# Forgetting attention's decays as a transfer with GpSimd adding the mask; the first product's units by k tile, the last one's by token block

## The chip, the cores and the metric

The kernel runs on one core of a Trainium2 chip. The metric is the time of one execution on the device in microseconds (us), as the median of several runs. The engines are named as the profile names them: PE is TensorE's matmul (PEld its weight load), DVE is VectorE, ACT is ScalarE, POOL is GpSimd, SP is SyncE, which here does nothing but issue transfers. All of them have their own queue of instructions, which they work off in order, and wait for each other by semaphores.

## What is computed

Two transformer blocks, one after the other, on a single sequence of 256 tokens with 1024 features, all in float32. The change touches the first product of the first block, the forgetting attention of the second block, and the very end.

```python
# first block: h = rmsnorm(x); proj = h @ w_in; its first 512 columns are gla's keys and queries
proj = h @ w_in[l]

def forgetting_attention(q, k, v, f_logit):          # 8 heads of 64, 256 tokens, f_logit [1, 256, 8]
    c = jnp.cumsum(jax.nn.log_sigmoid(f_logit), axis=1).transpose(0, 2, 1)
    ...
        sc = jnp.einsum('bhqd,bkhd->bhqk', qi, k) + ci[..., None] - c[:, :, None, :]
        mask = (start + jnp.arange(FOX_Q_BLOCK))[:, None] >= kpos[None, :]
        p = masked_softmax(sc, mask)
        return jnp.einsum('bhqk,bkhd->bqhd', p, v)

# the end of the second block
x = x + 0.5 * swiglu(rmsnorm_2(x, ffn2_norm), ffn2_w_gate, ffn2_w_up, ffn2_w_down)
return rmsnorm_2(x, final_norm)
```

A row of the softmax does not change when a constant is added to it, so the kernel leaves out `ci` and needs only minus c of the key, the same for all queries, and the mask.

## The kernel before

**Products by units.** Every weight matrix is cut into units of 128 x 1024 numbers (512 KB), in the order of use. For a unit `u`, SP fetches it into `raw[u % 4]` (`fetch`), ACT rounds it to the upper part `whi` (`split`, L1276), DVE subtracts to get the lower part `wlo` (L1615), and PE multiplies: three matmuls for each tile, upper by upper, lower by upper, upper by lower. SP fetches unit u + 4 when `wlo` of unit u is done. Both splits of unit u + 2 stand ahead of unit u's matmuls in the plan (`AHEAD = 2`).

**The plan.** `order()` yields one list of steps (split, unit, end of a product, "do", and "step" of a running task), and each engine runs through the same list and takes what concerns it (`run`). So a task such as `fox` is spread over the units of the products around it, one step after each unit, and its number of steps stands in `STEPS`. In this list the units `qk` (0 to 3) come first. Then `gv`, `g1`, "late_constants" and the tasks of the first mixer. In the second block: `qf`, `gf`, then the tasks `gf_tokens` and `decay`, the products `vf` and `kf` (4 units each), the task `fox`, `kv` (2 units), the task `cmp`, and `qn` (4 units), `ksw`, `vsw`.

**The start.** SP issues xT in four quarters with the first four units between them, then x, and then the constants `wg2`, `msk` and `cst`; ACT's queue issues `cols` and the identity `ident` (a part of `cst`). PE has 20 matmuls of ones to do first (`begin`, L1237).

**Forgetting attention.** `decay` on ACT and DVE computes c for 8 heads x 256 keys in `fx[0:8, 2, :]`. PE brings it to all 128 queries by a matmul of 8 rows with `sel`, a table with -1 in row h for head h (`decay` in `fox`, L1053), and then adds the scores to the same bank (L1049). DVE takes the bank, adds the mask from `cst` and takes the row peak in one instruction per head (`peaks`, L1911). The scores go in three steps: (0,0) for the first 128 queries and 128 keys of all heads, then (1,0) and (1,1) for the second 128 queries and 256 keys, four heads each. Between them stand units of `kv` and `qn`. `cst`'s scan mask is read by DVE early in the first mixer (`m_bcum`, L1792).

**The end.** `f2dn1` has 11 units, all added to two banks, one per block of 128 tokens. After the last unit DVE adds both to x (`out_sum`, L1751), ACT squares and sums (L1301), DVE adds the sums (L2170), POOL takes the power -1/2 (L2220, L2223), DVE polishes it in four small steps (L1639 to L1645), ACT and DVE scale each a half of the columns (L1575, L2175), and SP stores block by block (L2411).

## Time and profile before

| what | value |
|---|---|
| median of 3 runs | 1110.6 us (1110.48 to 1112.31) |
| the profiled execution, its own time | 1114.51 us |
| its span from first to last instruction | 1112.6 us |
| mean granted TensorE clock | 0.995 |
| PE busy | 1095.9 us, 98% of the span |
| DVE / ACT / POOL busy | 717.7 / 555.1 / 23.7 us |
| transfers | 210 MB, mean 189 GB/s |

The profiled execution took 1.9 us beyond its span, and 3.9 us more than the median of the runs. Times in rows are microseconds from the start of the span. In a row of the timeline the first number is the start, the second the length of the instruction or of the merged group (xN); in brackets stands how long the engine had been idle before it, and what released it. Matmuls overlap in the pipeline, so their lengths add up to more than the time they take. A matmul of plain float32 (L1053, L1237) counts as two in the trace.

### The profile page before, as it was taken

To read this page: it belongs to the slowest core of one execution; us is meant where nothing else is said; L and a number is where in the kernel's file an instruction comes from. 1 tells how busy PE (TensorE), PEld (TensorE's weight loads), DVE (VectorE), ACT (ScalarE), POOL (GpSimd) and SP (SyncE) were. 2 spreads that over 40 slices of the span, in tenths; PEclk is the share of its full clock that TensorE was granted. 3 is DMA by queue.
4 is the path that set the end of the run, shared out by engine and by line. 5 is a ranking of instruction groups with operands and counts; after the bars stand their busy time and mean duration, and the time that the engine had idled before them with its cause. 6 is when DMAs were issued, how large, how long until landed. Compare 5 with 4: busy or idle time off the path is not lost.

```text
span 1112.6 us, 18221 instructions
## 1 busy us (share of the span) xinstructions
PE 1095.9 (98%) x7562; PEld 987.2 (89%) x7562; DVE 717.7 (65%) x1074; ACT 555.1 (50%) x836; POOL 23.7 (2%) x43
## 2 busy tenths in 40 slices
PE   8999999999999999999999999999999999999996
PEld 8898878889999988899998899887788989999985
DVE  4687765877666655656566555667676657666653
ACT  5543574646444544544344446546745446445442
POOL 0000500000000000000000000000000000000000
PEclk9999999999999999999999999999999999999998
DMA  7654545655666665666676568333365445665661
GB/s 270 201 176 147 186 171 182 230 197 172 191 206 186 218 204 169 208 247 209 237 261 213 179 193 296 124 107 122 121 239 171 151 131 191 191 203 186 206 200 57
DMA packets 63245, 210.00 MB, mean 189 GB/s; under 512 B 7387, under 2 KB 14731, under 8 KB 62268
## 3 DMA queue, kind: packets, MB, share of 16 engines
q1 hardware_dynamic: 62876, 208.75, 56.6%
q8 instruction: 60, 0.98, 0.4%
q14 instruction: 21, 0.17, 0.1%
q10 hardware_dynamic: 288, 0.10, 0.0%
HBM read 205.39 MB, written 5.26 MB: 189 GB/s over the span
## 4 chain that ended last, share of the span: by engine, by line
PE 85%; DVE 6%; ACT 4%; DMA 3%; issue 1%; POOL 0%; SPq 0%; DVEq 0%; POOLq 0%; ACTq 0%
PE ps L847 13%; PE ps L850 13%; PE ps L849 13%; PE ps L839 12%; PE ps L841 12%; PE ps L840 12%; DMA raw<-in_wflat 3%; DVE wlo L1615 1%; PE ps L868 1%; ACT whi L1276 1%; PE ps L1004 1%; PE ps L915 1%; ACT m_Pb L1426 1%; PE ps L990 1%; PE ps L1200 1%
## 5 line engine op out<-in xcount | busy, mean ns | idle before, releaser
L847 PE MATMUL ps<-hT_hi,whi_b 128*128 128x256 f32 x1376 | 382.7, 278 | 1.5 <-DVE wlo_b L1615 1.5
L849 PE MATMUL ps<-hT_hi,wlo_b 128*128 128x256 f32 x1376 | 380.1, 276 | 0.0
L850 PE MATMUL ps<-hT_lo,whi_b 128*128 128x256 f32 x1376 | 380.1, 276 | 0.0
L1615 DVE TENSOR_TENSOR wlo<-raw,whi 128x1024 fp32r<-128x1024 f32 x176 | 215.3, 1239 | 114.9 <-ACT whi L1276 114.2
L1615 DVE TENSOR_TENSOR wlo_b<-raw,whi_b 128x1024 fp32r<-128x1024 f32 (+1 forms) x182 | 217.0, 1211 | 106.8 <-ACT whi_b L1276 106.5
L847 PEld LDWEIGHTS ps<-hT_hi,whi_b 128*128 128x128 f32 x1376 | 258.3, 188 | 5.1 <-issue 3.5
L849 PEld LDWEIGHTS ps<-hT_hi,wlo_b 128*128 128x128 f32 x1376 | 258.3, 188 | 0.3
L850 PEld LDWEIGHTS ps<-hT_lo,whi_b 128*128 128x128 f32 x1376 | 258.3, 188 | 0.0
L1276 ACT ACTIVATE whi<-raw 128x1024 fp32r<-128x1024 f32 x176 | 181.8, 1057 | 111.2 <-PE ps L841 89.8
L1276 ACT ACTIVATE whi_b<-raw 128x1024 fp32r<-128x1024 f32 (+1 forms) x182 | 182.7, 1042 | 34.4 <-PE ps L841 16.8
L839 PE MATMUL ps<-whi,hT_hi 128*128 128x512 f32 (+1 forms) x256 | 102.5, 400 | 2.3 <-DVE wlo L1615 2.3
L839 PE MATMUL ps<-whi,f_hid_hi 128*128 128x512 f32 x264 | 102.8, 389 | 0.0
L840 PE MATMUL ps<-wlo,f_hid_hi 128*128 128x512 f32 x264 | 102.7, 389 | 0.0
L841 PE MATMUL ps<-whi,f_hid_lo 128*128 128x512 f32 x264 | 102.7, 389 | 0.0
L841 PE MATMUL ps<-whi,hT_lo 128*128 128x512 f32 (+1 forms) x256 | 98.8, 386 | 0.0
L840 PE MATMUL ps<-wlo,hT_hi 128*128 128x512 f32 (+1 forms) x256 | 98.8, 386 | 0.0
L1346 ACT ACTIVATE f_sg<-f_sg 128x512 f32<-128x512 f32 x33 | 20.9, 633 | 124.2 <-DVE f_sg L1762 124.2
L839 PEld LDWEIGHTS ps<-whi,hT_hi 128*128 128x128 f32 x256 | 48.4, 189 | 15.6 <-issue 3.5
L839 PEld LDWEIGHTS ps<-whi,f_hid_hi 128*128 128x128 f32 x264 | 49.6, 188 | 10.2
L841 PEld LDWEIGHTS ps<-whi,f_hid_lo 128*128 128x128 f32 x264 | 49.5, 188 | 10.3
L840 PEld LDWEIGHTS ps<-wlo,f_hid_hi 128*128 128x128 f32 x264 | 49.5, 188 | 10.2
L841 PEld LDWEIGHTS ps<-whi,hT_lo 128*128 128x128 f32 x256 | 48.5, 189 | 9.9
(324 smaller groups left out, 1261.7 us busy)
## 6 DMA issues: line engine op xcount, KB each, us to landing
raw<-in_wflat SPq DMA_DIRECT2D x356, 512.0 KB, 3.8
wide<-scratch SPq DMA_DIRECT2D x1, 2048.0 KB, 10.4
m_w<-in_cmp_k_w SPq DMA_DIRECT2D x4, 512.0 KB, 6.4
m_w<-in_cmp_v_w SPq DMA_DIRECT2D x4, 512.0 KB, 6.2
m_alibi<-in_c_alibi SPq DMA_DIRECT2D x1, 1536.0 KB, 7.3
m_xT<-in_xT SPq DMA_DIRECT2D x4, 256.0 KB, 7.1
x<-in_x SPq DMA_DIRECT2D x2, 512.0 KB, 10.3
m_memT<-in_memT SPq DMA_DIRECT2D x1, 1024.0 KB, 5.7
```

Source lines behind the costliest of these rows:

```text
L839: e.matmul(o, xh, hi[:, k, :], start=first and k == 0, stop=False)
L840: e.matmul(o, xh, lo[:, k, :], start=False, stop=False)
L841: r = e.matmul(o, xl, hi[:, k, :], start=False, stop=last and k == kt - 1)
L847: e.matmul(o, hi[:, k, c], xs.h(k0 + k), start=first and k == 0 and f % 2 == 0, stop=False, skip_group_check=True)
L849: e.matmul(o, lo[:, k, c], xs.h(k0 + k), start=False, stop=False, skip_group_check=True)
L850: r = e.matmul(o, hi[:, k, c], xs.l(k0 + k), start=False, stop=last and k == kt - 1, skip_group_check=True)
L868: r = e.transpose(s[:, 256 * i + 128 * t:256 * i + 128 * t + 128], src(t)[:, 128 * (f + i):128 * (f + i) + 128], ident)
L915: r = e.matmul(ss[par][:, 128 * i:128 * i + 128], kk, qq, start=True, stop=True)
L990: r = e.transpose(s[:, 128 * i:128 * i + 128], Ps[qb][:, h, 128 * k:128 * k + 128], ident)
L1276: e.activation(slot(whi, u)[:, 0:k * n], raw[u % NRAW][:, 0:k * n], ACT.Copy).then_inc(*w_hi.did(u))
L1346: e.activation(b, b, ACT.Silu).then_inc(*silu.did(i, c))
L1615: e.tensor_tensor(slot(wlo, u)[:, 0:k * n], r, h.bitcast(F32), ALU.subtract).then_inc(*w_lo.did(u))
```

## The change

Three things change, and each stands alone.

1. **Start.** The units 0 to 3 are split on ACT and DVE in two pieces of 512 columns (one k tile each, `pieces`), unit 0 arrives by two transfers, and PE works k tile by k tile over the four feature tiles instead of feature tile by feature tile. `ident` moves from ACT's queue to SP's, behind `wg2`. `cst` and `msk` move from the start to "late_constants", ahead of the three loads that stood there.
2. **Forgetting attention.** `sel` and its load are gone, and so are the matmuls with it. DVE takes the logs with the other sign, so that its running sum is minus c. SP stores the 8 x 256 sums to DRAM (`decays`), waits for that, and loads them back repeated on 128 partitions (`dec`, 128 x 2048). POOL adds the causal mask of 128 x 128 to both 128 x 128 blocks that need it, for all heads (`dec0` and the second half of `dec`), and DVE adds `dec0` or `dec` in `peaks` in place of the mask.
3. **End.** The last two units of `f2dn1` are worked off by token block: first both units for tokens 0 to 127, then both for tokens 128 to 255, with a signal between. What follows goes block by block, with an own root for each, and the columns 512 to 1023 are first multiplied by the weight row and then by the root. The output leaves in three transfers, one of them from ACT's queue.

In the diff the first `decay` with a `+` is GpSimd's, the second SyncE's; then follow the core of `last_units` on TensorE and the body of `end` on VectorE.

```diff
-            for name, out, in_ in (("cols", cols[:, :], io["cols"]), ("ident", cst[:, 0:128], io["c_cst"][:, 0:128])):
-                e.dma_start(out, in_).then_inc(land[name].sem, 16)
+            e.dma_start(cols[:, :], io["cols"]).then_inc(land["cols"].sem, 16)
...
             def late_constants():
+                load("cst", cst[:, 128:C_ALL], io["c_cst"][:, 128:C_ALL])
+                load("msk", msk[:, :, :].rearrange("p l t -> p (l t)"), io["c_masks"])
                 load("gnw", gnw[:, :], bcast(io["gla_norm"], 128))
...
+                if u < NFIRST:
+                    for k in range(kt):
+                        q.wait_ge(*xs.ready(k0 + k))
+                        q.wait_ge(*w_lo.at(u, k))
+                        for f in range(n // 128):
...
             def fox():
                 def score(o, h, qb, L):
...
-                def decay(o, h, L, first):
-                    e.matmul(o, sel[0:8, h, :], fx[0:8, 2, 0:L], start=first, stop=False, skip_group_check=True)
...
+            def decay():
+
+                for _ in range(2):
+                    yield
+                q.wait_ge(*land["dec"].at())
+                mask = cst[:, C_CM:C_CM + 128].unsqueeze(1).to_broadcast([128, 8, 128])
+                e.tensor_tensor(dec0[:, :, :], dec[:, :, 0:128], mask, ALU.add)
+                e.tensor_tensor(dec[:, :, 128:256], dec[:, :, 128:256], mask, ALU.add).then_inc(*fox_g.did("biases"))
+                yield
...
+            def decay():
+                yield
+                q.wait_ge(*fox_v.at("decay"))
+                load("decays", decays, fx[0:8, 2, :])
+                yield
                 q.wait_ge(*used.at(ends["f1dn1"]))
-                load("sel", sel[0:8, :, :], io["c_sel"].rearrange("k (h i) -> k h i", h=8))
+                q.wait_ge(*land["decays"].at())
+                load("dec", dec[:, :, :].rearrange("p h k -> p (h k)"), bcast(decays, 8 * T))
+                yield
...
+                r = of(u, k0, 0)
+                if j == last:
+                    r.then_inc(*half_done.did())
+                    of(u - 1, k0 - kt, 1).then_inc(*used.did(u - 1))
+                    of(u, k0, 1).then_inc(*used.did(u))
...
+                added(0)     
+                weighed(0)
+                sum_of_squares(0)
+                added(1)
+                rstd(small("all", 1, "end", "r", 0), 1, "all", "end", 0)
+                sum_of_squares(1)
+                weighed(1)
+                scaled(0)
+                rstd(small("all", 1, "end", "r", 1), 1, "all", "end", 1)
+                scaled(1)
```

On SP's queue at the start of the program, this stood before (`raw_52` to `raw_55` are the four buffers of units; a row with x2 stands for two):

```order
L2304 DMA raw_55<-in_wflat 128x1024
L2298 DMA x<-in_x 128x1024 x2
L2298 DMA m_wg_98<-in_gla_w_g 16x256
L2298 DMA m_msk<-in_c_masks 128x1024
L2298 DMA cst<-in_c_cst 128x705
L2304 DMA raw_52<-in_wflat 128x1024 [waits weights_lower]
```

and now there stands:

```order
L2378 DMA raw_55<-in_wflat 128x1024
L2372 DMA x<-in_x 128x1024 x2
L2372 DMA m_wg_98<-in_gla_w_g 16x256
L2372 DMA cst<-in_c_cst 128x128
L2378 DMA raw_52<-in_wflat 128x1024 [waits weights_lower]
```

So unit 4 (the last row) has 128 x 1024 bytes and 128 x 705 float32 less ahead of it, and 128 x 128 float32 more.

On SP's queue around the products `vf` and `kf`, before (`m_w_142` is the second compression weight; the rows `raw_54`, `raw_55`, `raw_52` at the end are the two units of `kv` and the first of `qn`):

```order
L2304 DMA raw_53<-in_wflat 128x1024 [waits weights_lower]
L2298 DMA m_w_142<-in_cmp_v_w_2 128x4x256
L2304 DMA raw_54<-in_wflat 128x1024 [waits weights_lower]
L2298 DMA m_w_142<-in_cmp_v_w_2 128x4x256
L2304 DMA raw_55<-in_wflat 128x1024 [waits weights_lower]
L2304 DMA raw_52<-in_wflat 128x1024 [waits weights_lower]
```

and now:

```order
L2378 DMA raw_53<-in_wflat 128x1024 [waits weights_lower]
L2372 DMA m_w_142<-in_cmp_v_w_2 128x4x256
L2372 DMA decays<-m_fx 8x256 [waits fox_decay]
L2378 DMA raw_54<-in_wflat 128x1024 [waits weights_lower]
L2372 DMA m_w_142<-in_cmp_v_w_2 128x4x256
L2372 DMA m_dec<-decays 128x2048 [waits l_decays,unit_multiplied]
L2378 DMA raw_55<-in_wflat 128x1024 [waits weights_lower]
L2378 DMA raw_52<-in_wflat 128x1024 [waits weights_lower]
```

So the store and the repeated load stand ahead of units that PE needs soon, and SP waits in between for the store to land.

On DVE's queue at the end of the program, before:

```order
L1751 SCALAR_TENSOR_TENSOR x<-ps,x 128x512 [waits unit_multiplied]
L1751 SCALAR_TENSOR_TENSOR x<-ps,x 128x512
L2170 TENSOR_TENSOR sm<-sm 128x2 [waits squares]
L1639 TENSOR_TENSOR sm<-sm 128x2 [waits root_var]
L1641 TENSOR_TENSOR sm<-sm 128x2 [waits root_polish]
L1643 TENSOR_SCALAR sm<-sm 128x2 [waits root_polish]
L1645 TENSOR_TENSOR sm<-sm 128x2 [waits root_polish]
L2175 SCALAR_TENSOR_TENSOR f_xe<-x,sm,row 128x512 [waits root]
L2175 SCALAR_TENSOR_TENSOR f_xe<-x,sm,row 128x512
```

and now, from the first addition on:

```order
L2210 SCALAR_TENSOR_TENSOR x<-ps,x 128x512 [waits last_product_first_tokens]
L2216 TENSOR_TENSOR f_xe<-x,row 128x512 [waits unit_multiplied,bank0_out]
L2221 TENSOR_TENSOR sm<-sm 128x1 [waits squares]
L2210 SCALAR_TENSOR_TENSOR x<-ps,x 128x512 [waits unit_multiplied]
L1677 TENSOR_TENSOR sm<-sm 128x1 [waits root_var]
...
L2221 TENSOR_TENSOR sm<-sm 128x1 [waits squares]
L2216 TENSOR_TENSOR f_xe<-x,row 128x512 [waits bank1_out]
L2227 TENSOR_SCALAR f_xe<-f_xe,sm 128x512 [waits end_products,root]
L1677 TENSOR_TENSOR sm<-sm 128x1 [waits root_var]
...
L2227 TENSOR_SCALAR f_xe<-f_xe,sm 128x512 [waits end_products,root]
```

So the first block's work stands ahead of the second block's addition, and DVE's list has twice four small steps in place of four.

## Rows read from the trace of the kernel before

**Rows 1.** The page's part 1: busy time of each engine.

```profile
PE 1095.9 (98%) x7562; PEld 987.2 (89%) x7562; DVE 717.7 (65%) x1074; ACT 555.1 (50%) x836; POOL 23.7 (2%) x43
```

**Rows 2.** Sums by stretch: busy PE, PEld, DVE, ACT, POOL; clock, DMA share, GB/s.

```profile
15.00:20.00 5.00, 5.00 (x47) 5.00 (x46) 0.82 (x1) 1.45 (x4) 0.00 (x0) 1.00 1.01 397
20.00:25.00 5.00, 2.88 (x13) 2.18 (x12) 2.72 (x5) 4.75 (x8) 0.90 (x2) 0.90 0.13 46
25.00:30.00 5.00, 5.00 (x19) 4.04 (x18) 3.20 (x7) 0.80 (x2) 0.00 (x0) 0.76 0.67 210
```

**Rows 3.** The timeline of the first 50 us, single rows.

```profile
9.00 0.36 PE L847 MATMUL ps<-hT_hi,whi_b 128*128 128x256 f32 x1 [0.45 <-DVE wlo_b L1615]
...
20.22 1.06 ACT L1276 ACTIVATE whi<-raw 128x1024 fp32r<-128x1024 f32 x1 [2.54 <-DMA raw<-in_wflat]
...
22.59 0.50 PE L839 MATMUL ps<-whi,hT_hi 128*128 128x512 f32 x1 [2.12 <-DVE wlo L1615]
...
39.80 0.43 SPq L2298 DMA_DIRECT2D m_gnw<-in_gla_norm  x1
...
49.57 1.27 DVE L1792 TENSOR_TENSOR_SCAN m_bcum<-cst,m_lmn 128x256 f32<-128x256 f32 x2
```

**Rows 4.** The page's part 6: a repeated transfer, KB, us from issue to landing.

```profile
wide<-scratch SPq DMA_DIRECT2D x1, 2048.0 KB, 10.4
```

**Rows 5.** Sum over the three stretches that hold the matmuls of L1053.

```profile
sum 9.00, PE 6.02 PEld 4.66; mean PE 2.01 PEld 1.55
```

**Rows 6.** PE's timeline in forgetting attention, single rows.

```profile
695.89 2.05 PE L1053 MATMUL ps<-m_fx,m_sel 8*128 8x128 f32 x16
697.87 1.16 PE L1049 MATMUL ps<-m_kf,m_qf 64*128 64x128 f32 x16
...
717.70 0.64 PE L1068 MATMUL ps<-m_w,m_R 128*32 128x256 f32 x8 [0.17 <-DVE m_R L2124]
```

**Rows 7.** SP's queue between 679 and 697 us, single rows.

```profile
679.47 0.43 SPq L2298 DMA_DIRECT2D m_w<-in_cmp_v_w  x1
...
682.28 3.94 SPq L2304 DMA_DIRECT2D raw<-in_wflat  x2
```

**Rows 8.** Waits between 676 and 720 us: total, times, longest.

```profile
DVE m_Pb L1911 <- PE ps L1049: 4.8, 2, 2.6
```

**Rows 9.** ACT's timeline there: the split of the second unit of `kv`.

```profile
688.85 1.06 ACT L1276 ACTIVATE whi_b<-raw 128x1024 fp32r<-128x1024 f32 x1 [1.67 <-DMA raw<-in_wflat]
```

**Rows 10.** DVE's timeline in forgetting attention, single rows.

```profile
677.28 0.68 DVE L1895 TENSOR_TENSOR_SCAN m_fx<-m_fx 8x256 f32<-8x256 f32 x1
...
699.20 0.29 DVE L1911 CUSTOM_DVE_ANT_0 m_P0f<-ps,cst 128x128 f32<-128x128 f32 x1 [3.50 <-PE ps L1049]
```

**Rows 11.** Groups of POOL's instructions: busy us, mean ns, idle before.

```profile
L2261 POOL TENSOR_TENSOR m_t<-m_t 128x807 f32<-128x807 f32 x1 | 2.4, 2395 | 0.1
...
L2264 POOL TENSOR_TENSOR m_t<-m_t 128x530 f32<-128x530 f32 x1 | 1.1, 1074 | 0.1
```

**Rows 12.** Sums by stretch, as in group 2, within the last product.

```profile
1090.00:1100.00 10.00, 10.00 (x46) 8.29 (x45) 2.45 (x2) 1.58 (x2) 0.00 (x0) 1.00 0.01 2
```

**Rows 13.** The timeline of the end.

```profile
1103.00 1.29 DVE L1751 SCALAR_TENSOR_TENSOR x<-ps,x 128x512 f32<-128x512 f32 x2 [8.50 <-PE ps L841]
1103.72 0.63 ACT L1301 ACTIVATE junk<-x 128x512 f32<-128x512 f32 x1 [10.48 <-DVE x L1751]
...
1105.36 0.16 DVE L2170 TENSOR_TENSOR sm<-sm 128x2 f32<-128x2 f32 x1 [1.08 <-ACT junk L1301]
...
1106.62 0.16 DVE L1639 TENSOR_TENSOR sm<-sm 128x2 f32<-128x2 f32 x1 [1.09 <-POOL sm L2223]
...
1107.41 1.42 DVE L2175 SCALAR_TENSOR_TENSOR f_xe<-x,sm,row 128x512 f32<-128x512 f32 x2
1108.29 0.96 SPq L2411 DMA_DIRECT2D out<-f_xe  x2
```

**Rows 14.** The instructions on f_xe: transfers from issue to landing.

```profile
DMA to landing us min/median/max: 2.6/3.0/3.3
```

More of the change, by code:

```diff
@@ L673, in build @@
         end_v, end_a = signal("end_products"), signal("end_scaled")
+        half_done = signal("last_product_first_tokens")
         land = {n: Landing(sem("l_" + n)) for n in (
[L675 to L676 removed]
+            "raw0", "xT0", "xT1", "xT2", "xT3", "memT", "x0", "x1", "ident", "cst", "cols", "msk", "wg2", "wpl", "gnw", "row", "alibi", "row2", "pos0", "pos1", "hot",
+            "tbl", "w2k0", "w2k1", "w2v", "mem", "decays", "dec", "scr", "wide", "rel0", "rel1", "row3", "ck_out",
             "cv_out", "ck", "cv")}
@@ L739, in before_root, with pieces @@
             return {0: 1, 4: 6}.get(i, 0)
+        def pieces(u):
+            _, k, n, _ = units[u]
+            return [(c, slice(n * c, n * c + n)) for c in range(k)] if u < NFIRST else [(0, slice(0, k * n))]
         def once(work):
@@ L1898, in fox @@
             def fox():
-                yield from together("fox", [land["ck_out"].at(), land["cv_out"].at()])
+                yield from together("fox", [land["ck_out"].at(), land["cv_out"].at(), fox_g.at("biases")])
             def together(name, ready):
@@ L2166, in end @@
             def end():
-                es, e2, er = (small("all", n, "end", w) for n, w in ((4, "ss"), (2, "s2"), (2, "r")))
-                for n in range(2):
-                    q.wait_ge(*squared.at("end", n, 1))
-                e.tensor_tensor(e2, es[:, 0:2], es[:, 2:4], ALU.add).then_inc(*sums.did("end"))
-                rstd(er, 2, "all", "end")
-                q.wait_ge(*root.at("end"))
-                q.wait_ge(*used.at(ends["f2dn1"]))
-                for t in range(2):
-                    e.scalar_tensor_tensor(out=xe[:, t, 512:1024], in0=x[:, t, 512:1024], scalar=er[:, t:t + 1],
-                                           in1=row[:, 512:1024], op0=ALU.mult, op1=ALU.mult).then_inc(*end_v.did("second", t))
+                es = small("all", 4, "end", "ss")
@@ new lines, in added, with weighed @@
+                def added(t):
+                    xx = x[:, t, 512:1024]
+                    q.wait_ge(*(used.at(ends["f2dn1"]) if t else half_done.at()))
+                    e.scalar_tensor_tensor(out=xx, in0=ps.tile("f2dn1", t)[:, :], scalar=0.5, in1=xx, op0=ALU.mult,
+                                           op1=ALU.add).then_inc(*ps.emptied("f2dn1", t))
+                def weighed(t):
+                    q.wait_ge(*ps.out("f2dn1", t))
+                    q.wait_ge(*used.at(chunks["f2dn1"][-3]))
+                    e.tensor_tensor(xe[:, t, 512:1024], x[:, t, 512:1024], row[:, 512:1024],
+                                    ALU.mult).then_inc(*end_v.did("weighed", t))
@@ new lines, in sum_of_squares, with scaled @@
+                def sum_of_squares(t):
+                    q.wait_ge(*squared.at("end", 1, t))
+                    e.tensor_tensor(small("all", 1, "end", "s2", t), es[:, t:t + 1], es[:, 2 + t:3 + t],
+                                    ALU.add).then_inc(*sums.did("end", t))
+                def scaled(t):
+                    q.wait_ge(*root.at("end", t))
+                    q.wait_ge(*end_v.at("weighed", t))
+                    e.tensor_scalar(xe[:, t, 512:1024], xe[:, t, 512:1024], small("all", 1, "end", "r", t), None,
+                                    ALU.mult).then_inc(*end_v.did("second", t))
```

148 lines of the change are left out of this document (87 added, 61 removed).

## The prediction

> **What bounds the kernel now.** I read the share of busy time first: PE is busy 98% of the span, DVE 65% and POOL 2% [rows 1]. PE's granted clock is 1.00 of full speed (2.4 GHz) nearly everywhere, so time can come only from matmuls removed, from PE's few idle microseconds, or from what runs before PE starts and after it ends. I then looked for these in the sums by stretch and in the timelines.
>
> Start: PE stops near 20.5 us and resumes at 22.59, idle for 2.12 us, because the lower part of unit 4 isn't there. That unit's raw numbers landed at 20.22, where ACT's split begins after 2.54 us of idling for the transfer [rows 3]. The transfers are the limit: from 15 to 20 us they run at 397 GB/s with a share of 1.01 [rows 2]. Directly behind this idle stretch the granted clock is 0.90 and then 0.76, so for part of these ten microseconds it was at 1.2 GHz in place of 2.4; that loses (0.10 + 0.24) x 5 = 1.7 us [rows 2].
>
> Middle: the matmuls of L1053 keep PE busy for 6.02 us in three places [rows 5]. PE doesn't wait there, while DVE idles 3.50 us ahead of its first peaks [rows 10] and 4.8 us in all ahead of the next two [rows 8]. PE is the limit, DVE a close second.
>
> End: the clock is full and transfers are next to nothing from 1090 to 1100 us [rows 12], so the last unit is fed. Behind PE's end at about 1103.0 everything is a chain: additions, squares, POOL's root, scaling, and two stores, the last of which is issued at about 1108.9 [rows 13] and takes some 3.0 us [rows 14].
>
> **Start: -1.3 us.** Ahead of unit 4 SP no longer sends `msk` (128 x 1024 bytes, 128 KB) and `cst` (128 x 705 float32, 352.5 KB); `ident`'s 64 KB only changes its queue. 480 KB at 397 GB/s [rows 2] is 1.24 us (1.2 if KB are decimal), and where several queues share, a little more: I take 1.3, so the unit lands at 18.9 and PE resumes at 21.3. Finer pieces let PE begin up to 0.45 us earlier, which is its whole idling ahead of the first real matmul at 9.00 [rows 3], and finish the first four units earlier; I give that nothing, because PE then only waits longer for unit 4, and its end of waiting is set by the transfers. If unit 4's cover were gone it would be worth 0.4 at most. The split in pieces costs ACT and DVE four more instructions each, in stretches in which they idle for transfers (ACT is busy 1.45 us of 5 there) [rows 2]. The constants go to the queue at 39.8, in front of `gnw` [rows 3]. In a full queue a load takes up to 6.6 us (below), hence they are there by 46.4, and the first reader, DVE's scan, stands at 49.57 [rows 3]: nothing lost. Bounds: 0 if another transfer turns out to be late in their place, 1.7 with the 0.4.
>
> **Forgetting attention: -5.6 us.** Removed: the three sets of matmuls. The first runs from 695.89 to the scores' start at 697.87 [rows 6], 1.98 us for 2.05 busy; so the 6.02 us [rows 5] are worth about 5.8. In their place comes a path beside PE, which I follow to the first peaks:
>
> - The sums are ready at 677.28 + 0.68 = 677.96 [rows 10]. SP issues the store behind the load at 679.47 + 0.43 = 679.9 [rows 7].
> - A small store alone takes at least 2.6 us [rows 14]. But the queue is full: the second unit of `kv`, issued at 682.28 [rows 7], is split at 688.85 only, as soon as it has landed [rows 9]: 6.6 us. So the store lands between 682.5 and 686.5; I take the middle and SP's own time, and the repeated load is issued at 684.9.
> - The load writes 128 x 2048 float32, 1024 KB. The nearest row is `wide`, repeated too, with 2048 KB in 10.4 us [rows 4]; half is 5.2. The other way to it: it takes its place in the full queue, 1024 KB at 397 GB/s are 2.6 us, the unit behind it moves from 688.85 to 691.5, and the load lands a unit (512 KB, 1.3 us) ahead of that, at 690.2. Both ways give 690.1 to 690.2; I take 690.5. At worst it takes all of `wide`'s 10.4: 695.3.
> - POOL adds 128 x 1024 float32 twice. Its nearest rows are 1074 ns for 530 elements and 2395 ns for 807, 2.0 and 3.0 ns each [rows 11], so one add is 2.1 to 3.0 us and both 4.2 to 6.1. The biases are ready from 694.7 to 696.6, at worst (with the load at 695.3) at 701.4.
> - DVE's first peaks stood at 699.20 [rows 10] and can start 1.98 us earlier, at 697.2. The biases are there 0.6 to 2.5 us before.
>
> The Trainium skill (GPSIMD Engine Reference, 4.1 Engine selection, with the table in 3.1 Elementwise) speaks against this edit: it sends elementwise additions to VectorE, since GpSimd needs about twice as long with two inputs (4497 against 2293 ns for 2048 float32), which as an estimate makes one add here 2.25 us. The rows of this trace reach from there to slower; by either the adds would lie beside PE.
>
> Queued behind SP's wait are the units of `kv` and `qn`. The second of `kv` comes 2.6 us later, is split 1.06 us long [rows 9] and lowered about as long, and is ready by 693.9; PE wants it after the first scores, which now end at 697.87 + 1.16 - 1.98 = 697.05 [rows 6]. 3.1 us are to spare; each unit behind it moves by the same 2.6 and has PE's work between. If that cover were gone, each microsecond would count fully.
>
> What is late next is DVE. Ahead of its second and third peaks it idles 4.8 us in all, 2.6 at most at once [rows 8]; without 1.92 us of PE's work each, 0.7 and 0.2 are left. PE already waits 0.17 us for DVE later in this stretch, at 717.70 [rows 6]. So I let 0.2 of the 5.8 go: 5.6. Thanks to the 0.7 biases up to about 698 still cost nothing, and later ones cost what they are late.
>
> **End: -2.0 us.** The signal for tokens 0 to 127 comes 12 matmuls ahead of PE's end; at 46 in 10 us [rows 12] that is 2.6 us. Block 0's addition, square (0.63), sum and root, whose round over POOL is 1106.62 - 1105.36 = 1.26 us [rows 13], so lie beside PE, and are done by about 1103.0. Then DVE alone sets the end: addition of block 1 until 1103.7 (half of 1.29), the four small steps of block 0's root from 1103.7 to 1104.5 (1107.41 - 1106.62 = 0.79), sum and product with the row until 1105.4, scaling of block 0 (half of 1.42) until 1106.1, the four steps of block 1 until 1106.9 (POOL's part is done by 1105.8), scaling until 1107.6. The last stores, half a block each on SP and ACT, are issued then and take 2.6 to 3.0 us [rows 14]: 1110.3 to 1110.7, where the last one landed 1108.9 + 3.3 = 1112.2. I take -2.0. The price of the forms is unknown within bounds: the scaling by a scalar 0.4 to 0.7, and a store from ACT's queue as on SP's or with its 0.6 of spread [rows 14]; that gives 1.0 to 2.6.
>
> **Sum.** 1.3 + 5.6 + 2.0 = 8.9 us, three parts far from each other. The profiled execution goes from a span of 1112.6 to 1103.7 and from its own 1114.5 to 1105.6; the median of the runs lies 3.9 below that execution, and I take the same saving from it: 1110.6 - 8.9 = 1101.7. Own range, from the bounds of the terms taken together by half: 1100.3 to 1103.0. A measurement of this kernel can tell about 0.2% (2.2 us) from no change.
>
> **Rivals.**
>
> - *The clock doesn't fall after the shorter idle stretch* (17%). For it: the fall follows PE's one idle stretch of 2 us, which becomes 0.8 to 1.3 us. Against it: the stretch doesn't go away, and in a run of before that had no fall there is nothing to win. It gives 1.7 us more [rows 2]: 1100.0.
> - *Half of the forgetting attention's gain is lost* (14%). With the load at `wide`'s whole 10.4 us the biases come at 699.5 to 701.4, 1.5 to 3.4 after 698: 1103.2 to 1105.1, middle 1104.2. For it: DVE's slack is thin, and POOL's 3.0 ns per element isn't the ceiling when it reads beside a busy DVE. Against it: half the bytes of `wide`.
> - *Start and end bring little* (8%), 0.5 and 1.0 in place of 3.3: 1103.5.
> - *Slower, by the repeated load* (3%). The gain is gone when the biases come 8.9 us after 698, at 706.9. If the repeat of an 8 x 256 source were written by one of the 16 engines, 1024 KB at a sixteenth of 397 GB/s are 42 us; biases at 732, 34 late, +25: 1136. Against it: `wide` is such a repeat and moves 200 GB/s [rows 4].
> - *The change moves nothing that can be measured* (3%): two of these together, 1109 to 1111.
>
> The forecast itself has 55%. The range 1099.0 to 1105.3 holds it and the first three rivals but for their edges. Faster 0.94, same 0.03, slower 0.03.
>
> **What the profile will show.** Right: PE resumes for unit 4 near 21.3 with 0.8 to 1.5 idle; no L1053-like matmuls of 8 rows, the first peaks near 697.2 less the 1.3 of the start, and DVE idle ahead of them on PE, not on POOL; POOL's two adds at 2.1 to 3.0 us; the span's end 7.6 us behind PE's last matmul in place of 9.6. Wrong: DVE's peaks released by POOL, PE waiting at a unit of `kv` or `qn`, a wait on `cst` near 50 us, or a clock below 1.00 at a place where before had none, which is the one loss that this trace can't bound.

## The result

| | time |
|---|---|
| before, median of 6 runs | 1110.7 us (1110.19 to 1112.31) |
| changed, median of 6 runs | 1106.14 us (1103.58 to 1107.23) |
| ratio | 0.9954, 95% interval 0.9941 to 0.9966 |
| forecast | 1101.7 us, range 1099.0 to 1105.3 |

The kernel became faster by 0.46%, some 5 us, where 8.9 us were forecast, and the time lies outside the range: it is 0.8 us above its upper end. The profiled execution of the changed kernel has a span of 1103.6 us and a time of its own of 1105.67 us; the one of before had 1112.6 and 1114.51. So the two profiles differ by 8.8 to 9.0 us, nearly the sum of the forecast, and this is an accident: the parts of it are others.

The rows of after that answer to those of before. First the page's part 1, where 32 instructions of PE are gone (7562 in [rows 1]) and POOL has 5.9 us more:

```profile
PE 1088.7 (99%) x7530; PEld 981.7 (89%) x7530; DVE 721.7 (65%) x1085; ACT 555.7 (50%) x840; POOL 29.6 (3%) x47
```

The sums by stretch (columns as in [rows 2]). At the start the stretches that stood at 0.90 and 0.76 in [rows 2] have the clock at 1.00. But there is the same pair of numbers now at 690 to 700 us, where before had none, with PE busy for only 2.26 us of five:

```profile
15.00:20.00 5.00, 4.40 (x36) 4.13 (x36) 1.41 (x3) 4.34 (x10) 0.15 (x1) 1.00 0.87 342
20.00:25.00 5.00, 5.00 (x23) 4.11 (x22) 4.32 (x9) 2.77 (x4) 0.75 (x2) 1.00 0.39 124
25.00:30.00 5.00, 5.00 (x25) 4.17 (x25) 3.27 (x6) 1.06 (x1) 0.00 (x0) 1.00 0.94 282
690.00:695.00 5.00, 2.26 (x23) 1.84 (x22) 4.55 (x7) 2.34 (x2) 0.87 (x1) 0.90 0.71 240
695.00:700.00 5.00, 5.00 (x33) 4.49 (x32) 2.81 (x18) 3.17 (x17) 0.00 (x0) 0.76 0.52 156
```

The timeline of PE: the first product's first matmul, unit 4's first ([rows 3] had 9.00 and 22.59 for them), and the first scores of the forgetting attention ([rows 6]):

```profile
7.67 0.36 PE L843 MATMUL ps<-hT_hi,whi_b 128*128 128x256 f32 x1 [0.25 <-DVE wlo_b L1652]
...
19.44 0.50 PE L861 MATMUL ps<-whi,hT_hi 128*128 128x512 f32 x1 [0.60 <-DVE wlo L1652]
...
693.21 1.37 PE L1088 MATMUL ps<-m_kf,m_qf 64*128 64x128 f32 x16 [2.74 <-DVE m_kf L1721]
```

PE now idles 2.74 us ahead of the scores. It waits for `m_kf`, the keys that DVE writes out of the bank (L1721). DVE's timeline shows why that is late:

```profile
682.04 1.22 DVE L1652 TENSOR_TENSOR wlo_b<-raw,whi_b 128x1024 fp32r<-128x1024 f32 x1 [0.54 <-ACT whi_b L1313]
688.53 3.43 DVE L1652 TENSOR_TENSOR wlo_b<-raw,whi_b 128x1024 fp32r<-128x1024 f32 x1 [5.26 <-ACT whi_b L1313]
691.88 1.27 DVE L1721 SCALAR_TENSOR_TENSOR m_kf<-ps,rT 128x512 f32<-128x512 f32 x2
693.08 1.21 DVE L1652 TENSOR_TENSOR wlo_b<-raw,whi_b 128x1024 fp32r<-128x1024 f32 x1
694.74 0.29 DVE L1949 CUSTOM_DVE_ANT_0 m_P0f<-ps,m_dec 128x128 f32<-128x128 f32 x1 [0.45 <-PE ps L1088]
```

The subtraction of `kv`'s second unit, which stands ahead of `m_kf` on DVE's queue, is two things at once: late (5.26 us of idling before it) and long (3.43 us where its neighbours take 1.22). POOL, ACT and SP in the same place:

```profile
686.12 2.40 POOL L2352 TENSOR_TENSOR m_dec<-m_dec,cst 128x1024 f32<-128x1024 f32 x1 [28.23 <-DMA m_dec<-decays]
688.48 2.39 POOL L2353 TENSOR_TENSOR m_dec<-m_dec,cst 128x1024 f32<-128x1024 f32 x1
```

```profile
687.43 1.06 ACT L1313 ACTIVATE whi_b<-raw 128x1024 fp32r<-128x1024 f32 x1 [5.42 <-DMA raw<-in_wflat]
```

```profile
674.46 0.40 SPq L2372 DMA_DIRECT2D decays<-m_fx  x1
...
678.72 0.33 SPq L2372 DMA_DIRECT2D m_dec<-decays  x1
679.09 1.64 SPq L2378 DMA_DIRECT2D raw<-in_wflat  x2
```

The long subtraction begins 0.05 us after POOL's second addition (688.48) and ends at 691.96, 1.09 us after that addition's end at 690.87. A subtraction takes 1.22 us alone, so this one got next to nothing done while POOL's instruction ran. The lateness comes from SP's queue: the store took 4.3 us (674.46 to 678.72) and SP waited for it, and then the repeated load went out ahead of the unit. The unit's raw numbers came 4.1 us later against PE's work than before (687.43 here; 688.85 in [rows 9] is 683.35 when the 5.5 us are taken off by which this profile is ahead there). Which of the two, the wait or the load, makes it late is answered by two of the experiments: it is the load.

The end, some of DVE's last steps and the three stores; [rows 13] has the span's end 9.6 us behind PE's, here it is 1103.6 - 1096.1 = 7.5:

```profile
1096.11 0.69 DVE L2210 SCALAR_TENSOR_TENSOR x<-ps,x 128x512 f32<-128x512 f32 x1 [1.08 <-PE ps L894]
...
1098.27 0.48 DVE L2227 TENSOR_SCALAR f_xe<-f_xe,sm 128x512 f32<-128x512 f32 x1
...
1098.84 0.34 SPq L2492 DMA_DIRECT2D out<-f_xe  x1
...
1099.96 0.49 DVE L2227 TENSOR_SCALAR f_xe<-f_xe,sm 128x512 f32<-128x512 f32 x1
1100.48 0.34 SPq L2494 DMA_DIRECT2D out<-f_xe  x1
1100.72 0.35 ACTq L1615 DMA_DIRECT2D out<-f_xe  x1
```

### The profile page after: what moved, and what is told of

The parts are those of the page before. It is cut to its first block, busy times and chain, and to the rows that moved or that the text cites. A ratio compares the mean times of both kernels' runs of the same rounds, so it can differ in the third digit from the quotient of the medians.

```text
span 1103.6 us, 18182 instructions
## 1 busy us (share of the span) xinstructions
PE 1088.7 (99%) x7530; PEld 981.7 (89%) x7530; DVE 721.7 (65%) x1085; ACT 555.7 (50%) x840; POOL 29.6 (3%) x47
## 4 chain that ended last, share of the span: by engine, by line
PE 86%; DVE 5%; ACT 4%; DMA 3%; issue 1%; SPq 1%; POOL 0%; POOLq 0%; ACTq 0%; DVEq 0%
PE ps L869 13%; PE ps L861 13%; PE ps L871 13%; PE ps L872 13%; PE ps L863 13%; PE ps L862 13%; DMA raw<-in_wflat 2%; PE ps L911 1%; DVE wlo L1652 1%; DMA x<-in_x 1%; PE ps L1043 1%; ACT whi L1313 1%; PE ps L958 1%; ACT m_Pb L1463 1%; PE ps L1029 1%
## 5 line engine op out<-in xcount | busy, mean ns | idle before, releaser
L869 PE MATMUL ps<-hT_hi,whi_b 128*128 128x256 f32 x1344 | 374.4, 279 | 0.5 <-DVE wlo_b L1652 0.5
L871 PE MATMUL ps<-hT_hi,wlo_b 128*128 128x256 f32 x1344 | 371.8, 277 | 0.0
L872 PE MATMUL ps<-hT_lo,whi_b 128*128 128x256 f32 x1344 | 371.8, 277 | 0.0
L1652 DVE TENSOR_TENSOR wlo_b<-raw,whi_b 128x1024 fp32r<-128x1024 f32 (+1 forms) x186 | 219.6, 1200 | 109.5 <-ACT whi_b L1313 109.1
L869 PEld LDWEIGHTS ps<-hT_hi,whi_b 128*128 128x128 f32 x1344 | 253.0, 188 | 3.7 <-issue 2.3
L871 PEld LDWEIGHTS ps<-hT_hi,wlo_b 128*128 128x128 f32 x1344 | 253.1, 188 | 0.3
L872 PEld LDWEIGHTS ps<-hT_lo,whi_b 128*128 128x128 f32 x1344 | 252.9, 188 | 0.0
L1313 ACT ACTIVATE whi_b<-raw 128x1024 fp32r<-128x1024 f32 (+1 forms) x186 | 183.3, 1023 | 35.6 <-PE ps L863 15.2
L861 PE MATMUL ps<-whi,f_hid_hi 128*128 128x512 f32 x256 | 99.7, 389 | 0.0
L862 PE MATMUL ps<-wlo,f_hid_hi 128*128 128x512 f32 x256 | 99.6, 389 | 0.0
L863 PE MATMUL ps<-whi,f_hid_lo 128*128 128x512 f32 x256 | 99.6, 389 | 0.0
```

The lines of the kernel that those rows point to most:

```text
L861: e.matmul(o, xh, hi[:, k, :], start=first and k == 0, stop=False)
L862: e.matmul(o, xh, lo[:, k, :], start=False, stop=False)
L863: r = e.matmul(o, xl, hi[:, k, :], start=False, stop=last and k == kt - 1)
L869: e.matmul(o, hi[:, k, c], xs.h(k0 + k), start=first and k == 0 and f % 2 == 0, stop=False, skip_group_check=True)
L871: e.matmul(o, lo[:, k, c], xs.h(k0 + k), start=False, stop=False, skip_group_check=True)
L872: r = e.matmul(o, hi[:, k, c], xs.l(k0 + k), start=False, stop=last and k == kt - 1, skip_group_check=True)
```

## The experiments

Each ratio is against runs of the kernel before on the same chip, whose median was 1110.8, 1111.45, 1111.24 and 1111.19 us in the four sets. The intervals of the single ratios reach 0.10 to 0.19% to either side. A difference between two versions is therefore known only to some 0.2% or 2 us, and such differences are given below with what they may be off by, an estimate from the two intervals.

### Each part alone

**The start alone** (part 1 of the change on the kernel before).

> The kernel before with the change of the start alone. My theory of the small total gain: the start is worth about 1.3 us in a usual run (the moved bytes), 1109.3 to 1109.7 at the median, and the 5.5 us that the two profiles differ by up to 670 us is mostly a late part of one transfer and a clock fall of that one profiled execution of before. Rival: the start always wins what the two profiles show, then this kernel runs at 1105 to 1106. In its profile: unit 4 resumes PE near 19.5 to 21.3 us, idle under 1.5 us, no clock fall there.

Measured: 1109.27 us, ratio 0.9986 (0.9972 to 0.9999), 1.6 us. As the first theory had it. In its profile PE takes up unit 4 at 18.92 without idling, and the clock doesn't fall.

**The forgetting attention alone** (part 2).

> The kernel before with the change of the forgetting attention alone. Theory: 5.8 us of matmuls go, but PE waits 2.7 us for k's rounding on DVE and the clock falls behind it (1.7 us), so 1.0 to 1.8 us are won: 1108.9 to 1109.7. Rival: the loss is an accident of one execution, then it gives the forecast 5.6 us: 1105.1. In its profile: one DVE subtraction of 1024 columns beside POOL's second add takes over 3 us in place of 1.2, and PE waits over 2 us at the first scores.

Measured: 1109.87 us, ratio 0.9986 (0.9973 to 0.9999): 1.6 us, and 5.6 are outside the interval. In its profile PE waits 2.0 us for `m_kf`, DVE's subtraction takes 3.31 us, and the clock falls behind the wait (0.67 from 695 to 700 us).

**The end alone** (part 3).

> The kernel before with the change of the end alone. Forecast of this part: 2.0 us less, 1108.6 to 1108.8; the profile after showed 7.5 us from PE's last matmul to the end of the span against 9.6. Rival: the three transfers and ACT's queue give half of it back, 1109.6.

Measured: 1109.9 us, ratio 0.9986 (0.9973 to 0.9999), 1.6 us. The interval, 0.1 to 3.0 us, holds the 2.0 of the forecast and also half of it, so it doesn't decide against the rival. In its profile the span ends 7.5 us behind PE's last matmul.

**Start and end, without the forgetting attention.**

> The changes of start and end together on the kernel before, forgetting attention as it was. If the parts simply add, 1110.8 - 1.5 - 1.5 = 1107.7 or so, and the forgetting attention's part is the remaining 1.5 us of the changed kernel. If the forgetting attention costs more than it gives, this kernel is at or below 1106.

Measured: 1108.68 us, ratio 0.9979 (0.9968 to 0.999). That is 2.3 us (1.1 to 3.6), where start and end alone gave 3.2 together: no difference that can be told. The forgetting attention's part is the difference to 0.9954, 2.8 us give or take 1.9, which can't be told from its 1.6 alone.

### What is lost in the forgetting attention

**Without POOL's second addition.** The rows of the mask for the later keys are left out, so DVE's subtraction has nobody beside it.

```diff
-                e.tensor_tensor(dec0[:, :, :], dec[:, :, 0:128], mask, ALU.add)
-                e.tensor_tensor(dec[:, :, 128:256], dec[:, :, 128:256], mask, ALU.add).then_inc(*fox_g.did("biases"))
+                e.tensor_tensor(dec0[:, :, :], dec[:, :, 0:128], mask, ALU.add).then_inc(*fox_g.did("biases"))
```

> The changed kernel without POOL's second addition, so the later keys of tokens 128 to 255 aren't masked; nothing else differs. POOL is done before the subtraction of kv's second unit starts. Theory (POOL's second add holds DVE's subtraction for 2.2 us): the subtraction takes 1.2 us, PE's wait at the first scores falls from 2.7 to 0.5 or 0.8 us, the clock doesn't fall behind it, and 2 to 3.5 us are won against the changed kernel: 1102.6 to 1104.1. Rival (the late raw numbers are what counts): PE still waits over 1.5 us and the time is above 1104.6.

Measured: 1103.11 us, ratio 0.9934 (0.9921 to 0.9947), 2.2 us better than the changed kernel's ratio, give or take 2.0. DVE's and PE's timeline:

```profile
688.85 1.22 DVE L1652 TENSOR_TENSOR wlo_b<-raw,whi_b 128x1024 fp32r<-128x1024 f32 x1 [5.15 <-ACT whi_b L1313]
689.99 1.28 DVE L1721 SCALAR_TENSOR_TENSOR m_kf<-ps,rT 128x512 f32<-128x512 f32 x2
```

```profile
691.33 1.16 PE L1088 MATMUL ps<-m_kf,m_qf 64*128 64x128 f32 x16 [0.34 <-DVE m_kf L1721]
```

The raw numbers are as late as in the changed kernel (5.15 us of idling), yet the subtraction is back at 1.22 us and PE waits 0.34 us in place of 2.74. So the wait is there with POOL's second instruction and gone without it, while the unit is late in both.

**Sixteen small additions.**

```diff
-                e.tensor_tensor(dec0[:, :, :], dec[:, :, 0:128], mask, ALU.add)
-                e.tensor_tensor(dec[:, :, 128:256], dec[:, :, 128:256], mask, ALU.add).then_inc(*fox_g.did("biases"))
+                for o, s in ((dec0[:, :, :], dec[:, :, 0:128]), (dec[:, :, 128:256], dec[:, :, 128:256])):
+                    for h in range(8):
+                        r = e.tensor_tensor(o[:, h, :], s[:, h, :], mask[:, h, :], ALU.add)
+                r.then_inc(*fox_g.did("biases"))
```

> The changed kernel, with POOL's two additions of 1024 columns issued as sixteen of 128 columns. Theory (one engine of the two, POOL or DVE, holds what both need to read for a whole instruction): DVE's subtraction gets in between two small adds, takes 1.2 to 2.0 us in place of 3.4, PE's wait shrinks from 2.7 to about 1.0 us or less, the clock doesn't fall, and 2 to 3.5 us are won against the changed kernel: 1102.8 to 1104.2. Rival 1 (both only slow each other down by their share of reads): the subtraction stays at 3 us and over, no gain. Rival 2 (the late raw numbers of the second unit of kv are what PE waits for): the subtraction is faster but PE's wait stays over 2 us. The small adds may cost more in sum (up to 8 us in place of 4.8), which would make the biases late: then DVE waits for POOL at the first peaks.

Measured: 1105.59 us, ratio 0.9946 (0.9931 to 0.9961), which can't be told from the changed kernel. In its profile:

```profile
689.67 1.57 DVE L1652 TENSOR_TENSOR wlo_b<-raw,whi_b 128x1024 fp32r<-128x1024 f32 x1 [5.87 <-ACT whi_b L1313]
691.16 1.27 DVE L1721 SCALAR_TENSOR_TENSOR m_kf<-ps,rT 128x512 f32<-128x512 f32 x2
...
696.11 0.29 DVE L1949 CUSTOM_DVE_ANT_0 m_P0f<-ps,m_dec 128x128 f32<-128x128 f32 x1 [2.24 <-POOL m_dec L2354]
```

```profile
687.17 8.70 POOL L2354 TENSOR_TENSOR m_dec<-m_dec,cst 128x128 f32<-128x128 f32 x16 [28.73 <-DMA m_dec<-decays]
```

The subtraction takes 1.57 us: between two short instructions of POOL DVE gets its turn. That is what holding for a whole instruction predicts and a mere sharing doesn't. But sixteen additions take 8.7 us where two took 4.8, and the price that the expectation named comes: DVE waits 2.24 us for the biases, and what hangs on its peaks is late for PE too, at the first products with the softmax (L1029):

```profile
PE ps L1029 <- DVE m_P0f L1981: 1.6, 1, 1.6
```

The changed kernel's PE has no such wait there. At the scores PE still waits 1.5 us, as the raw numbers were late. What the shorter subtraction gives back is lost again in this way.

**The repeated load behind `kv`'s second unit.**

```diff
                 load("decays", decays, fx[0:8, 2, :])
                 yield
+                yield
                 q.wait_ge(*used.at(ends["f1dn1"]))
                 q.wait_ge(*land["decays"].at())
                 load("dec", dec[:, :, :].rearrange("p h k -> p (h k)"), bcast(decays, 8 * T))
-                yield
```

> The changed kernel with the repeated load issued one unit later on SyncE's queue, behind the second unit of kv. Theory of the lock: kv's unit is split early and escapes, but POOL's adds now fall on the next subtraction and on DVE's rounding of k (m_kf); PE waits 1 to 2.5 us there, no more than 1 us is won. Rival (the late raw numbers are what counts): the wait at the first scores is gone and 2 to 4 us are won, 1102.1 to 1104.1, unless the first peaks then wait for POOL's biases, which come 1.3 to 2 us later (near 692.5 us).

Measured: 1103.2 us, ratio 0.9932 (0.9919 to 0.9945). The first theory was wrong here: the wait at the scores is gone.

```profile
685.91 1.23 DVE L1652 TENSOR_TENSOR wlo_b<-raw,whi_b 128x1024 fp32r<-128x1024 f32 x1 [1.49 <-ACT whi_b L1313]
688.49 1.29 DVE L1721 SCALAR_TENSOR_TENSOR m_kf<-ps,rT 128x512 f32<-128x512 f32 x2 [1.36 <-PE ps L872]
691.10 3.43 DVE L1652 TENSOR_TENSOR wlo_b<-raw,whi_b 128x1024 fp32r<-128x1024 f32 x1 [1.32 <-ACT whi_b L1313]
```

The unit that was late is split at 684.81. Counted from the start of one and the same earlier subtraction of DVE (at 677.89 in the kernel before, 672.39 in the changed one, 673.10 here), that is 11.7 us, against 11.0 in the kernel before and 15.0 in the changed one. SP still waits for the store here, but the unit now goes out ahead of that wait and of the load. The hold is still there (3.43 us beside POOL's second addition at 691.07), but it falls on a subtraction that stands behind `m_kf`, not ahead of it. So it takes both, a late unit and a held subtraction, for the wait at the scores; either remedy takes it away. This one isn't free: the first peaks now stand behind the held subtraction, and PE waits for them later.

```profile
PE ps L1029 <- DVE m_P0f L1981: 1.3, 1, 1.3
```

**Store and load on ACT's queue.** SP's `decay` is gone, and ACT's goes on:

```diff
                 e.activation(fx[0:8, 0, :], fx[0:8, 0, :], ACT.Ln, bias=1.0).then_inc(*fox_a.did("ln"))
+                yield
+                q.wait_ge(*fox_v.at("decay"))
+                e.dma_start(decays, fx[0:8, 2, :]).then_inc(land["decays"].sem, 16)
+                yield
+                yield
+                q.wait_ge(*used.at(ends["f1dn1"]))
+                q.wait_ge(*land["decays"].at())
+                e.dma_start(dec[:, :, :].rearrange("p h k -> p (h k)"), bcast(decays, 8 * T)).then_inc(land["dec"].sem, 16)
```

> The changed kernel with the store of the decays and the repeated load issued from ACT's queue in place of SyncE's, which thus never waits. A small store then need not stand behind loads of 512 KB: it lands 2 to 3 us after issue instead of 4.2, and the load starts 3 to 4 us earlier. POOL adds from 682 to 687 in place of 686.1 to 690.9, which is where DVE idles in the changed kernel (683.3 to 688.5). If both causes are removed in this way, PE's wait at the first scores is under 1 us and 2.5 to 4 us are won: 1102.1 to 1103.6. Rival: the big load takes its share of the transfers anyhow and kv's second unit comes as late as before; then PE waits over 1.5 us and under 1.5 us is won.

Measured: 1101.72 us, ratio 0.9922 (0.9909 to 0.9936), 9.7 us under the kernel before by the medians of its set and 8.7 by the ratio. Against the changed kernel's ratio that is 3.6 us, give or take 2.0. PE has no wait at the scores in this profile. The time is the 1101.7 that was forecast for the change as it was. The transfers, POOL and DVE, one fence each:

```profile
672.93 0.52 ACTq L1456 DMA_DIRECT2D decays<-m_fx  x1
...
674.25 0.35 ACTq L1461 DMA_DIRECT2D m_dec<-decays  x1
```

```profile
680.83 3.36 POOL L2360 TENSOR_TENSOR m_dec<-m_dec,cst 128x1024 f32<-128x1024 f32 x1 [22.51 <-DMA m_dec<-decays]
684.16 2.39 POOL L2361 TENSOR_TENSOR m_dec<-m_dec,cst 128x1024 f32<-128x1024 f32 x1
```

```profile
679.58 2.36 DVE L1660 TENSOR_TENSOR wlo_b<-raw,whi_b 128x1024 fp32r<-128x1024 f32 x2 [2.39 <-ACT whi_b L1313]
684.56 3.08 DVE L1660 TENSOR_TENSOR wlo_b<-raw,whi_b 128x1024 fp32r<-128x1024 f32 x1 [2.62 <-ACT whi_b L1313]
688.51 1.23 DVE L1660 TENSOR_TENSOR wlo_b<-raw,whi_b 128x1024 fp32r<-128x1024 f32 x1 [0.87 <-ACT whi_b L1313]
```

The store is there within 1.3 us, with no load of 512 KB ahead of it on its own queue, and the load goes out 4.5 us earlier than from SP (674.25 against 678.72). POOL's first addition is the other side of the coin: it comes while DVE subtracts, and takes 3.36 us in place of 2.40. The second holds one subtraction (3.08 us), for which PE isn't waiting. Both are over at 686.55, before the subtraction of `kv`'s second unit begins at 688.51, and that one takes 1.23 us.

Of the two causes only the hold is gone, though. The unit is late still: SP issues it earlier now, without waiting for the store, but its raw numbers come at 687.41, 14.6 us behind the same earlier subtraction (at 672.82 here), against 15.0 in the changed kernel. Here the rival of the expectation was right: the repeated load of 1024 KB delays this unit from either queue, and SP's wait for the store adds 0.5 us at most. What the rival drew from it, that PE would go on waiting, didn't come. In a second profile of the same version:

> The version with ACT's queue once more, for another profile: is PE's wait at the first scores again under 0.3 us, and the clock at 1.00 from 660 to 720 us? Theory: yes to both, 1101 to 1102. Rival: the slow part of a transfer that made kv's second unit late comes back at times, then 1 us or more of waiting and 1103 or over.

It took 1101.44 us, with no wait for `m_kf` and the clock at 1.00 from 660 to 720 us.

**ACT's queue and small additions together.**

> The changed kernel with store and load of the decays on ACT's queue, and POOL's additions in sixteen of 128 columns. In the run with ACT's queue alone one subtraction was still held (3.1 us in place of 1.2) but nothing waited for it any more. Theory: the small adds free that subtraction (1.2 to 1.6 us) and change nothing at the end, 1101.4 to 1102.4; the biases are there by 691 us. Rival: 8.7 us of small adds make the first peaks wait for POOL, 1 us or more is lost.

Measured: 1101.56 us, ratio 0.9917 (0.9902 to 0.9931): no difference to two additions that can be told. What is held there costs PE no wait any more.

**The forgetting attention alone, by ACT's queue.**

> The kernel before with the change of the forgetting attention alone, store and load of the decays on ACT's queue. With SyncE's queue this part won 1.5 us. Theory (its 5.8 us were given back by the held subtraction and by the late raw numbers behind it, both gone here): 5.3 to 7.2 us against the kernel before, 1104.0 to 1105.9 where that stands at 1111.2. Rival (start and end matter to it, for instance by where the clock falls): under 4 us here, over 1107.2.

Measured: 1105.06 us, ratio 0.9952 (0.9934 to 0.9971), 5.3 us (3.2 to 7.3) where the same part by SP's queue gave 1.6. So the 5.6 of the forecast lie inside the interval once the hold no longer meets the late unit. The difference is 3.8 us, give or take 2.5. The clock goes with it: the mean granted clock of the eleven runs by SP's queue is 0.9955, of the seven by ACT's 0.9970, which as an estimate is 1.7 us of 1106; the rest is about what PE waits (2.0 us). Two of the seven runs still took 1107.45 and 1108.13 us at mean clocks of 0.995 and 0.996.

### What the removal is worth, and the clock

**The matmuls of 8 rows left out**, nothing in their place.

> The kernel before without the matmuls of 8 rows (L1053 in it) and with nothing in their place: the decays are computed and not used, so the forgetting attention's result is that without decays. It shows what the removal alone is worth. Theory (those matmuls keep PE busy and yet the clock falls behind them in many executions): 5.8 us for the matmuls and up to 1.7 us for the fall, 5.8 to 7.5 us against the kernel before: 1103.7 to 1105.4 where that stands at 1111.2, and no stretch below 1.00 near 690 us. Rival (the fall comes from the scores of 64 rows, whatever stands ahead of them): 5.6 to 5.8 us and the fall still there.

Measured: 1104.65 us, ratio 0.994 (0.9924 to 0.9957), 6.7 us (4.8 to 8.4). The matmuls alone are 5.8, and the interval holds that. Its profile has the clock at 1.00 from 685 to 705 us.

**Three more profiles.** The kernel before, twice:

> The kernel before once more, unchanged, for another profile. Theory: the profiled execution that the prediction read lay 3.9 us over the median because in it one part of unit 4's transfer came 2 us after the others and the clock fell behind PE's idle stretch (1.7 us). Another execution then resumes PE for unit 4 near 20.5 to 21.5 us, without the fall near 25 us, and its span is 1108 to 1109.5. Rival: each execution shows the same start, and the median differs for another reason.

> The same again, as a third profile of the kernel before. What is asked is how often the clock falls, and behind what: an idle stretch of PE at the start, or the matmuls of 8 rows near 696 us, where PE doesn't idle. The part on the end alone showed a fall there (0.89 and 0.77 in two stretches of 5 us), so my theory is that executions of the kernel before show one at either place; rival: none in these two.

They took 1110.56 and 1110.08 us, with spans of 1108.7 and 1108.2. Sums by stretch of the first, and its PE in the same place:

```profile
20.00:25.00 5.00, 5.00 (x23) 4.13 (x23) 4.03 (x10) 3.21 (x4) 0.90 (x2) 1.00 0.42 143
25.00:30.00 5.00, 5.00 (x25) 4.19 (x24) 3.72 (x6) 1.06 (x1) 0.00 (x0) 1.00 0.82 240
690.00:695.00 5.00, 5.00 (x40) 4.53 (x40) 0.83 (x8) 1.80 (x2) 0.00 (x0) 0.77 0.55 196
695.00:700.00 5.00, 5.00 (x32) 4.36 (x31) 2.43 (x14) 3.56 (x17) 0.00 (x0) 0.89 0.30 87
```

```profile
19.89 0.50 PE L839 MATMUL ps<-whi,hT_hi 128*128 128x512 f32 x1
...
690.37 2.05 PE L1053 MATMUL ps<-m_fx,m_sel 8*128 8x128 f32 x16
692.35 1.84 PE L1049 MATMUL ps<-m_kf,m_qf 64*128 64x128 f32 x16
```

Unit 4's first matmul is at 19.89, with no idling in front of it, where the profile that the prediction read has 22.59 and 2.12 us [rows 3]. And the clock falls, but near 692.5 us, behind the 16 matmul records of 8 rows, with PE busy for all of the ten microseconds; the same in the second one (0.74 and 0.92). The profile of the end alone has it near 693.9 (0.89 and 0.77). The changed kernel once more:

> The changed kernel once more, unchanged, for another profile. Theory: PE waits 2.4 to 2.8 us for m_kf, the subtraction beside POOL's second add takes over 3 us, and the clock falls there in this execution too (1105 to 1107); without the fall it would be near 1103.6. Rival: the wait is an accident of the first profile, under 1.5 us here.

It took 1104.46 us. PE waited 2.4 us for `m_kf`, and DVE's subtraction took 3.44 us beside POOL's addition, but the clock stayed at 1.00. So the wait came in both profiles, and the fall behind it in one.

**Only the constants moved.** The transfers of the start alone, with the first units whole and in the old order. The diff is against the version with the start alone.

```diff
-NFIRST = 4
+NFIRST = 0
...
-                if i:
-                    fetch(i)
-                    continue
+                fetch(i)
```

> The kernel before with only the transfers of the start changed: msk and cst at late_constants, ident on SyncE's queue; the first units whole and by feature tiles, unit 0 by one transfer. The start alone gave 1.5 us. Theory (the time is set by when unit 4 lands, pieces or not): the same 1.2 to 1.6 us here, 1109.3 to 1109.8 against a before of 1110.8 to 1111.4. Rival (the pieces count, since PE begins earlier and the idle stretch isn't only unit 4's): under 0.8 us here.

Measured: 1109.54 us, ratio 0.9988 (0.9979 to 0.9998), so 1.3 us (0.2 to 2.3), near the start's whole 1.6. This doesn't settle it: in its profile unit 4 is taken up at 19.54, only 0.35 us before the 19.89 of the kernel before, but the clock doesn't fall at 692. In the profile with the pieces too (the start alone) PE starts at 7.77 and takes up unit 4 at 18.92. How much of 1.3 us is in the transfers, and how much in where the clock falls, stays open.

## Why the prediction was wrong

**The start, -1.3.** The size fits (1.6, from 0.1 to 3.1), the picture was that of one execution. The idle stretch of 2.12 us and the clock fall behind it were not seen again in two more profiles of the kernel before; there the unit's last part came near 17.5 us, not 20.2. The term rested on one execution, and that one lay 3.9 us over the median. The prediction noted these 3.9 us and still priced its steps by the rows of that execution. Over all profiles the step is there and smaller: unit 4's first matmul stands at 19.9 to 22.6 us, in the middle 20.3, in the seven with the old start, and at 18.8 to 20.8, in the middle 19.4, in the ten with the new one. The pieces, to which I gave nothing, let PE begin at 7.7 to 8.4 in place of 8.8 to 9.0, and what that is worth isn't settled. The rival of the clock fits that one execution, but was put down as a gain on the median, though two of the three profiles of before don't have that fall at the start. The 9.0 us by which the spans of the two profiles differ are 5.5 us up to the forgetting attention (679.47 in [rows 7] became 673.98), 1.4 in it (717.70 in [rows 6] became 710.82) and 2.1 at the end.

**Forgetting attention, -5.6: the step that failed.** That the matmuls go and are worth 5.8 us is right; leaving them out gave 6.7 (4.8 to 8.4). The path beside PE was sized well: load issued at 684.9 on the old time scale (here 678.72, which is 684.2 there) and landed by 686.12 (691.6 there, forecast 690.5), adds of 2.40 us within 2.1 to 3.0, biases in time for the first peaks. What failed are two sentences. One: "by either the adds would lie beside PE". They lie beside PE, but not beside DVE: POOL's instruction holds DVE's subtraction for its whole length. I asked how long the additions take and whether their result is in time, not what runs on DVE in these microseconds. The other: that the second unit of `kv` is lowered by 693.9 and has 3.1 us to spare. It was lowered at 691.96, which is 697.5 on the old scale: its raw numbers came 4.1 us later in place of 2.6, and the hold added 2.2. And its slack was measured against PE's need of that unit, but it stands ahead of `m_kf` on DVE's queue, which PE needs sooner. Together this cost PE 2.0 to 2.7 us of waiting in three profiles, and in two of the three the clock fell behind it, for another 1.7. By comparison of the two ways to issue the transfers, 1.6 against 5.3 us, it is 3.8 us give or take 2.5. That it is also just what is missing from the forecast (8.9 against 5.1) is closer than the intervals can vouch for.

The hold could be read from the trace of before, in the first block's pooling, where POOL adds 1084 columns from 121.89 on:

```profile
121.28 4.15 DVE L1615 TENSOR_TENSOR wlo<-raw,whi 128x1024 fp32r<-128x1024 f32 x2
...
121.89 2.46 POOL L2259 TENSOR_TENSOR m_t<-m_pu 128x1084 f32<-128x1084 f32 x1
```

Two subtractions take 4.15 us there and 2.36 elsewhere. The second of them takes 3.02 and ends at 125.43, 1.08 us after POOL's addition, as in the changed kernel. (The addition itself began while the first subtraction still ran, 0.6 us before its end, and took no longer for it, so not every overlap shows a hold.) And the row of 2395 ns for 807 elements [rows 11], which I read as 3.0 ns per element, stands at 124.43, while that subtraction still ran, and very likely holds a wait for DVE: 1024 elements took 2405 ns with DVE idle, 2.3 ns each. The Trainium skill (SBUF — State Buffer, SBUF: two separate sides) says that VectorE and GpSimd have one pair of ports in common, which is locked for a whole instruction and not shared, also against a VectorE instruction with two inputs in SBUF. The runs here agree: 3.43 against 1.22 us beside one long addition, 1.57 beside short ones.

**The end, -2.0.** The sum fits: 9.6 us from PE's end to the span's became 7.5, timed at 1.6 (0.1 to 3.0), and the last stores were issued 4.4 and 4.6 us behind PE's end, where 4.6 was worked out. Two of its steps missed and cancelled: the prediction had POOL's part of block 1 done in time, but DVE waited 0.44 us for it, and the two scalings took 0.48 and 0.49 us in place of 0.71 each.

**The rivals.** Half of the gain lost in the forgetting attention was given 14% and 1104.2 us, but by biases that are late. DVE waited for PE at the first peaks, not for POOL. The outcome was 1.9 us above it, the mechanism another, and the high end of the range should have had room for what the prediction had not looked at: two engines that add at the same time.

## What to carry to other kernels

Before work goes to GpSimd, look at what VectorE does in the same microseconds: an addition of 2.4 us there can stop a subtraction of 1.2 us for its whole length, and it matters when something that PE needs stands behind it in VectorE's queue. A small store and the load that depends on it go out sooner on a queue without large loads ahead than on the one that feeds the weights; here that moved the additions to where they hold nothing that PE needs. A large load still delays the units behind it from either queue. And when the profiled execution is over the median by more than a term of the sum, take a second profile before that term is believed.

## What the runs showed of the hardware

- The granted clock fell to its lower level (1.2 GHz of 2.4) for 3.4 us without any idle PE: in two profiles of the kernel before, and in that of the end alone, behind matmuls that use 8 of 128 rows. Four other profiles with these matmuls don't have it there (the first of before, start alone, constants moved, start and end). Of the seven profiles without these matmuls in which PE waited at most 0.4 us at the scores, none has it. These counts hint that the matmuls bring it about; they don't show it. Behind idling of 2.0, 2.1 and 2.7 us it fell as well, behind 2.4 us once not.
- A GpSimd addition and a VectorE subtraction, each with both inputs in SBUF, held each other where they met: 3.43 us in place of 1.22 for a subtraction, 3.36 in place of 2.40 for an addition. One overlap of 0.6 us in the kernel before cost the addition nothing that shows.
- A store of 8 KB was usable 4.3 us after its issue behind loads of 512 KB on SP's queue, and after 1.3 us on ACT's queue, where nothing stood ahead.
- A GpSimd addition costs more per element when it is short: 0.46 us for 128 columns (the middle one of sixteen; the longest took 1.44, with DVE at work beside it) against 2.40 for 1024.
